# A macaron trunk on eight cores: ring of four rounded units, four more deep slots, and own tokens in two column halves

**Profile.** How to read it: one execution, slowest core, us unless ns; L and a number is a source line. 1 busy time by engine, 2 the same in 40 slices (tenths; PEclk the granted TensorE clock), 3 DMA queues, 4 the chain that set the end, 5 groups by cost and what they waited for, 6 DMA issues and landing times.

```text
span 848.1 us, 11652 instructions; the slowest of 8 cores (822.7 to 848.1 us)
## 1 busy us (share of the span) xinstructions
PE 821.4 (97%) x4369; PEld 673.8 (79%) x4369; DVE 603.9 (71%) x908; ACT 469.1 (55%) x708; POOL 4.0 (0%) x20
## 2 busy tenths in 40 slices
PE   6999999999999999999999999999999999989996
PEld 4877999999998888988788778888888888864332
DVE  4699999999995223287798789888688886762122
ACT  6454455555582222256727578776787767864123
POOL 0000000000000000000000000000000000000000
PEclk9999999999999999999999998888888888999888
DMA  7612222223334332226747889999979999757994
GB/s 207 186 39 72 100 100 101 100 104 117 114 126 118 104 95 94 100 77 199 224 149 247 269 285 307 343 316 344 295 238 337 338 324 315 224 186 235 329 337 149
DMA packets 50138, 168.47 MB, mean 199 GB/s; under 512 B 5362, under 2 KB 8730, under 8 KB 50082
## 3 DMA queue, kind: packets, MB, share of 16 engines
q1 hardware_dynamic: 50082, 167.73, 60.5%
HBM read 167.44 MB, written 0.26 MB: 198 GB/s over the span
## 4 chain that ended last, share of the span: by engine, by line
PE 85%; DVE 7%; DMA 3%; ACT 3%; issue 2%; SPq 0%; DVEq 0%; ACTq 0%
PE ps L2018 72%; PE ps L2024 6%; DMA spare<-stream 2%; PE ps L2247 1%; PE ps L2447 1%; ACT w_hi L759 1%; PE ps L2403 1%; PE ps L2220 1%; DVE w_lo L1311 1%; DVE xn L1428 1%; PE ps L2208 1%; DMA consts<-consts_in 1%; DVE oc_lo L1457 1%; ACT m_v L957 0%; DVE ta L1415 0%
## 5 line engine op out<-in xcount | busy, mean ns | idle before, releaser
L1311 DVE TENSOR_TENSOR w_lo<-raw,w_hi 128x1024 fp32r<-128x1024 f32 (+1 forms) x77 | 91.2, 1194 | 62.0 <-ACT w_hi L759 61.9
L2018 PE MATMUL ps<-oc_hi,w_hi 128*128 128x256 f32 x448 | 127.7, 285 | 3.4 <-DVE sums L1500 1.9
L2018 PE MATMUL ps<-oc_lo,w_hi 128*128 128x256 f32 x448 | 127.5, 285 | 0.0
L2018 PE MATMUL ps<-oc_hi,w_lo 128*128 128x256 f32 x448 | 127.5, 285 | 0.0
L759 ACT ACTIVATE w_hi<-raw 128x1024 fp32r<-128x1024 f32 (+1 forms) x77 | 78.5, 1031 | 63.8 <-PE ps L2018 59.6
L2018 PEld LDWEIGHTS ps<-oc_hi,w_hi 128*128 128x128 f32 x448 | 86.7, 194 | 4.1 <-DVE w_lo L1487 2.8
L2018 PEld LDWEIGHTS ps<-oc_lo,w_hi 128*128 128x128 f32 x448 | 86.7, 194 | 0.0
L2018 PEld LDWEIGHTS ps<-oc_hi,w_lo 128*128 128x128 f32 x448 | 86.7, 193 | 0.0
L2018 PE MATMUL ps<-w_hi,xs_hi 128*128 128x512 f32 (+1 forms) x180 | 78.5, 436 | 3.3 <-DVE xs_lo L1870 1.7
L2018 PE MATMUL ps<-w_hi,xs_lo 128*128 128x512 f32 (+1 forms) x180 | 75.7, 420 | 0.0
L2018 PE MATMUL ps<-w_lo,xs_hi 128*128 128x512 f32 (+1 forms) x180 | 75.5, 420 | 0.0
(11 more groups left out here) (347 smaller groups left out, 1793.1 us busy)
## 6 DMA issues: line engine op xcount, KB each, us to landing
raw<-stream SPq DMA_DIRECT2D x61, 512.0 KB, 5.9
deep_mix<-stream SPq DMA_DIRECT2D x50, 512.0 KB, 9.7
raw<-gate_up SPq DMA_DIRECT2D x41, 512.0 KB, 3.6
deep_x<-stream SPq DMA_DIRECT2D x36, 512.0 KB, 10.2
deep_x_hi<-stream SPq DMA_DIRECT2D x33, 512.0 KB, 10.2
deep_x_lo<-stream SPq DMA_DIRECT2D x33, 512.0 KB, 10.1
deep_gain<-stream SPq DMA_DIRECT2D x18, 512.0 KB, 9.4
spare<-stream SPq DMA_DIRECT2D x18, 512.0 KB, 10.0
```

Source lines behind the costliest of these rows:

```text
L1311: dve.tensor_tensor(lo[:, at, cols], src[:, cols], hi[:, at, cols].bitcast(F32), ALU.subtract).then_inc(lo_split, 1)
L2018: ins = pe.matmul(dst, lhs, rhs, start=start and n == 0, stop=stop and n == 2)
```

**Timings so far.**

| | us |
|---|---|
| two runs | 843.34 and 905.18 (median 874.26) |
| the profiled execution | 849.8 |
| its span on the slowest core (core 2, clock 0.936) | 848.1 |
| span of the shortest core (core 0, clock 0.979) | 822.7 |
| PE, VectorE, ScalarE busy in core 2 | 821.4, 603.9, 469.1 |
| 650 to 700 us of core 2: PE busy, clock, DMA share | 50.00, 0.81, 1.00 |
| one rounding of a unit: `w_hi` on ScalarE, `w_lo` on VectorE (means) | 1.031, 1.194 |
| HBM read | 167.44 MB |

**Computes.**

```python
D_MODEL, SEQ, DEPTH, CHUNK, D_FF = 1024, 512, 2, 64, 2816

def rmsnorm(x, g):
    return x * lax.rsqrt(jnp.mean(x * x, axis=-1, keepdims=True) + EPS) * g

def swiglu(h, w_gate, w_up, w_down):
    return (silu(h @ w_gate) * (h @ w_up)) @ w_down

for i in range(DEPTH):                       # layer 0: mLSTM, layer 1: sliding-window attention
    f1 = swiglu(rmsnorm(x, g[0]), w_gate[i, 0], w_up[i, 0], w_down[i, 0])
    x = x + 0.5 * rmsnorm(f1, g[1])
    hm = rmsnorm(x, g[2])
    y = mlstm_mixer(hm, ...) if i == 0 else swa_mixer(hm, ...)   # each ends in @ w_out (1024 x 1024)
    x = x + rmsnorm(y, g[3])
    f2 = swiglu(rmsnorm(x, g[4]), w_gate[i, 1], w_up[i, 1], w_down[i, 1])
    x = x + 0.5 * rmsnorm(f2, g[5])
```

**Change tried.**

- `TAIL` becomes 4, so the ring has 4 places all along; the room of the two others and of `at_lo` holds four more deep slots (`deep_near`), 30 in all.
- `WHOLE` begins with the attention layer's output projection: those 8 units are no longer split, and each is two matmuls over the own 64 tokens. The two halves are now halves of the *columns* of the output, not of K: PSUM partitions 0 to 63 hold columns 0 to 511, partitions 64 to 127 hold columns 512 to 1023, in one bank. `xt` is laid out the same way (`OWN_COLS`) from there on.
- The down projection of the last SwiGLU does the same (`own_out`). Its gate and up projections keep the halves of K.
- The two last boundaries become `own_boundary`: one bank, one square; the square sums of the halves are added by a matmul with `both`.
- Operand copies of the last SwiGLU wait for four transposes in place of eight.
- In the first SwiGLU, `LATE_SUMS` moves the second `add_weights` and some low parts behind the first products' additions.
- `window_mask` is loaded later, and the output leaves by two DMA queues.

```diff
-TAIL = 6
+TAIL = 4
+LATE_SUMS = {2: (), 3: (), 4: (8,), 5: (9, 10), 6: (11, 12)}
-WHOLE = range(B_F[OWN_FFN], B_END)
+WHOLE = range(B_W + W_OUT, B_END)
+OWN_P = 3
+WHERE = (slice(0, CHUNK), slice(CHUNK, TQ))
+STAT_OWN = 1
+OWN_COLS = slice(WIDE, D)
+OWN_IDLE = (2, 5, 2)
+FIRST_LAP += [(NEAR_ROOM, n) for n in range(4)]
...
+                    elif room == NEAR_ROOM:
+                        sp.wait_ge(og_turned, len(GROUPS))
...
-                    elif u < B_RING + TAIL:
-
-                        act.wait_ge(og_turned, len(GROUPS))
                     else:
-                        act.wait_ge(unit_used, u - TAIL + 1)
+                        act.wait_ge(unit_used, u - RING + 1)
...
+            def own_boundary(p):                        # ScalarE
+
+                n, factor = p - OWN_P, 4.0 if HALVES[p] else 1.0
+                act.wait_ge(unit_used, NEXT[p])
+                act.activation(sq[:, n, :], ps[:, 0, :], ACT.Square, accum_out=y_ss[:, p, 0:1]).then_inc(y_sq, 1)
+                act.wait_ge(stat_folded, 2 * n + 1)
+                act.activation(t_root[:, 2 * p:2 * p + 1], ps[:, STAT_OWN, 2 * n:2 * n + 1], ACT.Sqrt,
+                               bias=eps[:, HALVES[p]:HALVES[p] + 1], scale=factor / D).then_inc(t_root_ready, 1)
+                if n:
+                    act.wait_ge(x_ready, QUARTERS * OWN_P + 2)
+                    act.dma_start(out_d[:, OWN_COLS], xt[OWN, OWN_COLS]).then_inc(out_sent, 16)
+                    return
+                act.wait_ge(x_turned, QUARTERS * p + 1)
+                for k in range(KT):
+                    g = gain_col(*PRE[p], k)
+                    act.activation(x_own[:, k, :], ps[:, XT_BANK[k % 4], WHERE[k // 4]], ACT.Copy,
+                                   scale=consts[:, g:g + 1]).then_inc(xs_hi_ready, 1)
...
             def slot_split_lo(s):                       # VectorE
-                if (s + 1) % PRODUCTS == 0 and s + 1 < SLOTS:
+                if s == PRODUCTS + 1:
+                    add_weights(1)
+                if (s + 1) % PRODUCTS == 0 and PRODUCTS < s + 1 < SLOTS:
                     add_weights((s + 1) // PRODUCTS)
...
                 for s in range(LEAD):
                     slot_split_lo(s)
-                hidden(5)
+                    if s == 2:
+                        hidden(5)
                 for s in range(SLOTS):
                     if s:
                         after_product(*divmod(s - 1, PRODUCTS))
-                    slot_split_lo(s + LEAD)
+                    for v in LATE_SUMS.get(s, (s + LEAD,)):
+                        slot_split_lo(v)
...
+            def own_boundary(p):                        # VectorE
+
+                dve.wait_ge(y_sq, OWN_P + p + 1)
+                dve.tensor_tensor(tb[:, :], ps[:, 0, :], tb[:, :], ALU.mult).then_inc(y_gained, 1)
+                inverse(2 * p)
+                dve.wait_ge(t_rs_ready, 2 * p + 1)
+                dve.wait_ge(y_gained, OWN_P + p + 1)
+                dve.wait_ge(x_moved, 1)
+                dve.scalar_tensor_tensor(out=xt[:, OWN_COLS], in0=tb[:, :], scalar=t_rs[:, 2 * p:2 * p + 1],
+                                         in1=xt[:, OWN_COLS], op0=ALU.mult, op1=ALU.add).then_inc(x_ready, 1)
+                if p == OWN_P:
+                    inverse(2 * p + 1)
...
+            def fold_stat(n, src):                      # TensorE
+
+                pe.wait_ge(region_zero, 2 + 2 * KV + 2)
+                pe.matmul(ps[:, STAT_OWN, n:n + 1], both[:, :], src, start=True, stop=True).then_inc(stat_folded, 1)
+
+            def own_boundary():
+
+                p = OWN_P
+                keep_running(OWN_IDLE[0], IDLE_BANK)
+                pe.wait_ge(y_sq, 2 * p + 1)
+                fold_stat(0, y_ss[:, p, 0:1])
+                keep_running(OWN_IDLE[1], IDLE_BANK)
+                pe.wait_ge(x_ready, QUARTERS * p + 1)
+                for k in range(KT // 2):
+                    ins = pe.transpose(xs_turned(k), xt[:, WIDE + k * P:WIDE + (k + 1) * P], ident[:, :])
+                ins.then_inc(x_turned, 1)
+                keep_running(OWN_IDLE[2], IDLE_BANK)
+
+            def own_out(u, block, start, stop):
+
+                src = landed_unit(u)
+                halves(0, (block, src[:, 0:WIDE]), (block, src[:, WIDE:UNIT]), start, stop).then_inc(unit_used, 1)
...
-                AT = (at_hi, at_lo)
-                for k in range(KT - 2):
-                    pe.wait_ge(att_lo, k // 4 + 1)
-                    out_unit(ub + W_OUT + k, k, AT)
+                for k in range(KT):
+                    pe.wait_ge(att_kept, k // 4 + 1)
+                    own_out(ub + W_OUT + k, at_own[:, k, :], k == 0, k == KT - 1)
...
-                last_units(ub + W_OUT + KT - 2, [(ALL, KT - 2), (ALL, KT - 1)], AT, False)
```

More of the change, by code:

```diff
@@ L230 @@
 NEVER = 2.0 ** 100
-X_ROOM, X_HI_ROOM, X_LO_ROOM, SPARE, KEYS_ROOM, DECAY_ROOM, RAW_ROOM, EARLY_ROOM, GAIN_ROOM = range(9)
+X_ROOM, X_HI_ROOM, X_LO_ROOM, SPARE, KEYS_ROOM, DECAY_ROOM, RAW_ROOM, EARLY_ROOM, GAIN_ROOM, NEAR_ROOM = range(10)
 FIRST_LAP = [(GAIN_ROOM, 0), (GAIN_ROOM, 1)]
@@ L315, in build @@
                 mix.enter_context(nc.sbuf_tensor("use_room", [P, 3, D], F32))
[L316 to L319, removed]
+                at_own = sb("at_own", [P, KT, CHUNK], F32, mix)
+                mix.enter_context(nc.sbuf_tensor("at_room", [P, 3, KT * CHUNK], F32))
+                deep_near = sb("deep_near", [P, 4, UNIT], F32, mix)
             own.enter_context(nc.sbuf_tensor("near_room", [P, 9, D], F32))
@@ L403, in build @@
         t_ss = sb("t_ss", [P, len(POST)])
-        eps = sb("eps", [P, 1])
+        eps = sb("eps", [P, 2])
         t_root = sb("t_root", [P, 2 * len(POST)])
@@ L492, in build @@
         up_folded = sem("up_folded")
-        y_folded = sem("y_folded")
+        stat_folded = sem("stat_folded")
         xt_kept = sem("xt_kept")
@@ L525, in build @@
         tok_lo = sem("tok_lo")
-        b_zero = sem("b_zero")
         kv_kept = sem("kv_kept")
@@ L542, in build @@
         po_ready = sem("po_ready")
-        halo_zero = sem("halo_zero")
-        att_hi = sem("att_hi")
-        att_lo = sem("att_lo")
+        att_kept = sem("att_kept")
+        x_moved = sem("x_moved")
         def slot_of(u):
@@ L552, in slot_of @@
             room, n = FIRST_LAP[r]
-            home = (deep_x, deep_x_hi, deep_x_lo, spare, deep_mix, deep_mix, raw, deep_mix, deep_gain)[room]
+            home = (deep_x, deep_x_hi, deep_x_lo, spare, deep_mix, deep_mix, raw, deep_mix, deep_gain, deep_near)[room]
             return home[:, n, :], deep_landed[r], landed_before[r] + 16 * ((u - B_DEEP) // DEEP + 1)
         def weights(u):
[L558 to L561, removed]
+            return (w_hi, w_lo), u % RING
         def slot_at(s):
@@ L682, in _ @@
                 load_unit(u, stream[u - B_M])
[L683 to L687, removed]
+            sp.wait_ge(x_ready, QUARTERS * OWN_P + 2)
+            sp.dma_start(out_d[:, 0:WIDE], xt[LO, OWN_COLS]).then_inc(out_sent, 16)
             sp.wait_ge(out_sent, 16 * 2)
@@ L699, in _ @@
             pool.memset(u_conv[:, 0:TAPS - 1], 0.0).then_inc(zeroed, 1)
-            pool.memset(eps[:, :], EPS).then_inc(zeroed, 1)
+            pool.memset(eps[:, 0:1], EPS).then_inc(zeroed, 1)
+            pool.memset(eps[:, 1:2], 4.0 * EPS).then_inc(zeroed, 1)
             pool.wait_ge(zeroed, 2)
@@ L715, in _ @@
             for g in range(KV):
[L716 to L723, removed]
+                pool.memset(b_k[g][0][HD:P, :], 0.0).then_inc(region_zero, 1)
+                pool.wait_ge(region_zero, 2 * g + 3)
+                pool.memset(b_k[g][1][0:HD, :], 0.0).then_inc(region_zero, 1)
+                pool.wait_ge(region_zero, 2 * g + 4)
+            for half in WHERE:
+                pool.tensor_tensor(both[:, half], ident[:, LO], ident[:, OWN], ALU.add).then_inc(region_zero, 1)
         @block.scalar
@@ L1097, in keep_gain @@
             def keep_gain(p):
-                for h in range(2):
-                    act.wait_ge(gain_spread, 2 * p + h + 1)
+                for h in range(2 if p < OWN_P else 1):
+                    act.wait_ge(gain_spread, p + OWN_P + 1 if p >= OWN_P else 2 * p + h + 1)
                     act.activation((tb, tc)[h][:, :], ps[:, GAIN_BANK[h], :], ACT.Copy)
-            def y_square(p, h, src, own):
-                act.activation(sq[own, h, :], src, ACT.Square, accum_out=y_ss[own, p, h:h + 1]).then_inc(y_sq, 1)
             def boundary(p):
                 factor = 4.0 if HALVES[p] else 1.0
-                last = p == len(POST) - 1
-                own = OWN if last else slice(0, P)
                 for h in range(2):
@@ L1114, in boundary @@
                         act.wait_ge(unit_used, NEXT[p])
[L1115 to L1122, removed]
+                    act.activation(sq[:, h, :], ps[:, h, :], ACT.Square, accum_out=y_ss[:, p, h:h + 1]).then_inc(y_sq, 1)
                 act.wait_ge(y_sq, 2 * p + 2)
                 act.wait_ge(y_part_ready, p + 1)
```

(125 more changed lines are left out.)

29 lines of the change are left out of this document (7 added, 22 removed).

**Forecast.** With TensorE and the weight stream both dense from 500 us, PE work and serial boundary chains were taken to count. Terms: 1.5 + 2.3 - 0.7 + 1 + 2 - 1.5 = 4.6 us off, predicted 841 us, range 829 to 853.

**After the run.** The kernel needs nearly the same time, 0.21% less.

The changed kernel takes 844.89 us (median of 43 runs) against 847.14 us (42 runs of the kernel before): ratio 0.9979, 95% interval 0.997 to 0.9987, so about 2 us less. Forecast were 4.6 us less. The chips differ too: on the chip of this result cores 2 and 3 ran at a mean clock of 0.94 and set the time, while on those of the experiments all eight ran near 1.00 and the kernel before took 822 to 823 us.

A forecast was written before the change was run, and what follows sets the result against it.

The forecast's parts named there:

- the ring of 4: Two wide layers: 4 rounded weight units in place of 6 were put at 1.5 us more time.
- three units of lead leave 1.9 us for anything else: Two wide layers: at 1.4 us of PE per unit and 1.03 + 1.19 us rounding, VectorE or ScalarE has 1.9 us spare.
- a stall in every chunk: Shorter ring stalls PE 1 us in each of 12 chunks and at three boundaries: 15 us, giving about 856 us.
- The output projection: Attention layer: 48 matmuls (11.4 us) become 32 (8.3 us), about 0.8 us returns as wait for b_p: 2.3 us off.
- The boundary into the last layer: Square starts only after the last matmul, all eight operand copies follow one wide addition: 0.7 us on, estimated.
- The start: First SwiGLU: VectorE does first additions before the next weight sums; PE waits 1.9 us for sums there, 1.5 us off.
- The end: Behind the last matmul: one bank without folding should take 2.5 us, so 2 us off.
- The last layer: Same 264 matmuls; four more slots finish the stream about 6 us earlier, but DMA wait is 0.5 us: 1 us off.

**Why the size was wrong.**

Forecast were 4.6 us less, measured 2.2 us less: the direction held and the size did not. PE is TensorE here, the ring holds weight units that ScalarE has rounded (`w_hi`) and VectorE has given a low part (`w_lo`), and the two wide layers are the second and third SwiGLU. By terms:

**The main cause: the ring of 4 costs far more than the 1.5 us that it was given.** On a chip with all cores near clock 1.00, the same kernel took 821.33 us with four rounded units and 813.25 us with six, at 26 slots each: 8.1 us, all of it in the two wide layers (2.1 and 6.2 us on core 2). Put alone into the kernel before, with some roundings of the attention layer moved to make room for it, the ring of four gave 840.41 for 823.2 us. On cores 2 and 3 of the result's chip, which set its time, the two wide layers grew by 2.0 us (112.7 + 113.1 to 113.3 + 114.5) and 5.5 us (111.0 + 111.3 to 113.3 + 114.5), while every other stretch got shorter, and on core 2 4.4 us of waits for the low part of a weight unit appeared where there were none.

The step that failed was "three units of lead leave 1.9 us for anything else". That is an average of steady running, 3 x 1.4 us less 1.03 + 1.19 us (2.0 us). In steady running no trace speaks against it: with ring 4 on the chip near clock 1.00, PE has no wait for `w_lo` within FFN 0 and none from 620 us on until FFN 1 ends. The forecast's other case, a stall in every chunk, did not occur either. The waits come where other work bunches: 1.53 us at the end of each wide layer and four of 0.30 to 0.82 us at and behind the boundary between them. The trace of the changed kernel at the end of FFN 1, core 2 (start, length, engine, operation):

```profile
713.21 0.39 ACT L1192 ACTIVATE hs_hi<-ps 128x256 fp32r<-128x256 f32 x1 [0.49 <-PE ps L2472]
...
713.62 1.28 ACT L1199 ACT_TABLE_LOAD   x1
...
714.91 0.20 ACT L1199 ACTIVATE gate_b<-ones 128x1 f32<-128x1 f32 x1
715.02 1.04 ACT L755 ACTIVATE w_hi<-deep_x_lo 128x1024 fp32r<-128x1024 f32 x1
...
716.10 1.23 DVE L1316 TENSOR_TENSOR w_lo<-deep_x_lo,w_hi 128x1024 fp32r<-128x1024 f32 x1 [1.25 <-ACT w_hi L755]
...
717.47 0.52 PE L2006 MATMUL ps<-w_hi,hs_hi 128*128 128x512 f32 x1 [1.14 <-DVE w_lo L1316]
```

The last operand's copy, the load of the square root's table (1.28 us) and its first use delay the next rounding from 713.21 to 715.02 us, and PE stands for 1.14 us. The load is ahead of the boundary so as not to stand in it, but the short ring makes it visible anyway: with the ring of six the same load stands at 587.96 and at 686.52 us of core 2, and no wait for `w_lo` is recorded. No run moved the load, so its share of the cost is read from traces alone. The Trainium skill ("ScalarE: Activation LUTs", What ACT_TABLE_LOAD costs) gives 1283 ns for the load, which this trace confirms with 1.28 us; it adds a drain of about 1380 ns for each switch, and here the next instruction starts 0.01 us behind the load and the load 0.02 us behind the copy before it, so no such drain is seen. Just behind the boundary into FFN 1, from 612 to 625 us, four more waits cost 1.9 us.

**The output projection** was forecast at 2.3 us off. From the reciprocal of the boundary ahead of the attention layer to the projection's last matmul it is 40.6 us before (724.5 to 765.12) and 38.3 us after (722.0 to 760.28): 2.3 us. The agreement is luck, as errors cancel inside. The last sixteen matmuls took 0.226 us each and not 0.259 us, as the clock was 1.00 there. The wait for the attention probabilities (`b_p`) grew by 1.5 us and not 0.8 us. And the forecast had nothing for the clock: behind the second of these waits, 2.3 us long, the granted clock of core 2 fell to 0.52 and 0.63, near the lower of its two levels (1.2 GHz), while it was 1.00 in every window from 738 to 766 us before the change:

```profile
752.00:754.00 2.00, 2.00 (x10) 0.90 (x8) 0.00 (x0) 0.30 (x2) 0.00 (x0) 0.52 0.32 129
754.00:756.00 2.00, 2.00 (x12) 0.45 (x10) 0.00 (x0) 1.83 (x3) 0.00 (x0) 0.63 0.70 262
```

In one run of the changed kernel on a chip near clock 1.00, core 3 shows such a fall behind the same wait (0.78 and 0.80 from 728 to 736 us) and core 2 does not (1.00); their attention layers take 39.7 and 38.0 us. So the fall costs 1.7 us, which cores 2 and 3 of the result's chip paid (39.7 us) and its cores 0 and 1 did not (38.0 and 37.9 us). Why one core falls and another does not is open.

**The boundary into the last layer** was forecast 0.7 us longer and is (3.1 to 3.8 us between last and first matmul).

**The start**, with weight sums moved behind the first additions, was forecast 1.5 us shorter; the products of the first SwiGLU take 1.8 us less (166.1 to 164.3 us on core 2), and this change alone, in the kernel before, gave 820.51 for 822.22 us. But the wait for the sums that the forecast rested on went from 1.9 to 2.5 us; the place was right and the row was not the one that shrank.

**The end** was forecast 2 us shorter; from last matmul to end of the span 7.2 us became 5.6 us. The chain up to the last addition went from 4.5 to 2.4 us, near the 2.5 us forecast, and what follows it went from 2.7 to 3.2 us.

**The last layer** was forecast 1 us shorter, because the recorded wait for DMA was 0.5 us. From first to last matmul it is 1.9 us shorter on core 2 (72.7 to 70.8 us), where the clock was 0.84 to 0.96 and PE was the limit. The recorded wait had told the cores apart. Between the marks, cores 0 to 3, with 0 to 0.5 us of waits for DMA in the last layer before, gained 2.4 to 2.7 us; cores 4 to 7, with 3.5 to 4.2 us of them, gained 8.7 to 12.8 us, and after the change no core waited for DMA there. But the wait gives the cores and not the size. On core 2 of a chip near clock 1.00, PE waited 5.2 us for DMA in the last layer with the ring of four and 26 slots, and the four more slots alone shortened that layer from 74.4 to 67.3 us.

That difference explains why the result is small. The four slots pay back all but about 1 us of the ring's 8 us where the stream limits the last layer; the changed kernel then reaches 815.8 us beside 812.32 to 815.5 us with the ring of six. On the slow cores, which set the time, the last layer belongs to PE (mean clock 0.89 before and after), the slots have little to give, and the ring's waits stay. An estimate for the ring there: the other terms, 1.8 + 2.3 - 0.7 + 1.9 + 1.6 = 6.9 us, less the measured 2.2 us, leave 4.7 us, between the 2.0 and 5.5 us that the wide layers of cores 2 and 3 grew by. It is rough, as the terms are from two single executions.

Open is how much of the ring's cost the clock gives back on the slow cores. In 620 to 660 us of core 2 it was 0.83 before and 0.90 after, with more waits around, but no chip with such cores turned up for the experiments, so the ring of six was never timed there.

**What to carry to other kernels.**

A ring's lead has to be set against the longest burst of other work on its engines, here a table load and an operand copy in a row, and not against their mean load. Before trading rounded units for raw slots, ask on the core that sets the time whether the stream or TensorE is the limit there: slots help in the first case and gave little in the second. The waits for DMA core by core answered that here (0 to 0.5 us against 3.5 to 4.2 us), while the DMA share, 1.00 in the middle of the last layer on both kinds of core, did not. And a wait of TensorE that grows by a microsecond can cost more than itself where the granted clock falls behind it.

**What the runs showed of the hardware.**

The cores of one die differ. From 650 to 700 us of the result's chip core 2 was granted 0.81 of the full 2.4 GHz, the mean of the stretch and not one of the two levels, and cores 0 and 1 of the same die 1.00, the upper level, all with TensorE busy; the lines are of the changed kernel, core 2 and core 0:

```profile
650.00:700.00 50.00, 50.00 (x196) 41.60 (x196) 41.06 (x38) 35.67 (x37) 0.00 (x0) 0.81 0.99 330
```

```profile
650.00:700.00 50.00, 48.47 (x235) 40.13 (x233) 41.14 (x42) 39.37 (x48) 0.00 (x0) 1.00 0.99 331
```

The Trainium skill ("TensorE: Matmul & The Clock Gate", the note on the peak-current limiter in the section Seeing it yourself) has a whole die go to 13/16, which is 0.8125, once three of its cores run dense matmuls. The figure agrees with core 2. That it takes the whole die does not agree with cores 0 and 1, and on three other chips there are runs in which all eight cores ran the kernel before at a mean clock of 0.99 or more: it took 822 to 823 us there and 847.14 us here.

The granted clock can also fall for a few microseconds behind a wait of TensorE, in some cores of a run and not in others: to 0.52 and 0.63 on core 2 of the result behind a wait of 2.3 us, while core 1 took the same layer in 1.8 us less (39.7 and 37.9 us).
